# Operand tiles at multiples of 512 bytes and stacked running sums, in a three-block float32 model kernel

## The chip, the cores and the metric

The kernel runs on one core of one Trainium2 chip. The metric is device time in microseconds (us) from launch to end of one execution, median of three runs.

## What is computed

The reference takes x (256 tokens by 1024 features, float32) through three blocks. Every product of weights is a plain float32 product; only what the change touches is cut out here.

```python
# block 1 (twice a half-step FFN around a mixer), d_model 1024, d_ff 2816
x = x + 0.5 * swiglu(rms_norm(x, w), w_gate, w_up, w_down)
x = x + mixer(rms_norm(x, w))        # layer 0: Mamba-2 scan; layer 1: latent attention
x = x + 0.5 * swiglu(...)
# Mamba-2 scan, 32 heads in 8 groups of 4, chunks of 128 tokens
acs = cumsum(dt * a)                 # running sums of the decay exponent
seg = acs[:, None] - acs[None, :]
decay = exp(where(mask, seg, -inf))
y_diag = einsum(C B^T, decay, x * dt)
# block 2: mLSTM, differential attention and retention side by side, an output product each, one
# more product, and a last FFN (w_ffn_in 1024 x 5632, w_ffn_out 2816 x 1024)
```

## The kernel before

The kernel is one hand-ordered program. Each engine has its own stream of instructions, written out in order, with counted semaphores between them; nothing is scheduled by a planner.

**Weights.** They come in blocks of 2048 columns on 128 partitions (1 MB) through three slots. For each block SyncE issues two transfers into `raw` (`load_block`, L293), ScalarE rounds it to the reduced format float32r in `whi` (`split_hi`, L300), and VectorE writes the rest into `wlo = raw - whi` (`split_lo`, L305). Activations are held as such pairs too: `XTh`/`XTl` (one tile `XT`, the two halves side by side), `aTh`/`aTl` for the FFN's inner activations, `last_hi`/`last_lo` for its last chunk, `gTh`/`gTl` after the scan, `cTh`/`cTl` in the latent attention, `HTh`/`HTl` in block 2.

**Products.** A float32 product is three float32r matmuls, hi by hi, hi by lo, lo by hi, added up in PSUM. A matmul instruction of the program has a stationary operand of 128 x 128, which is loaded ahead of it (PEld in the profile), and a moving one of 256 or 512 columns. There are three forms:

- gate and up products (`mul_pairs`, `mul_first_pairs`; L379 and L380): `whi` stationary against both halves of `XT` in one matmul of 512 columns, then `wlo` against `XTh`, 256 columns;
- feature products (`mul_features`, L371 to L373; also L412 to L414): three matmuls of 256 columns, weights stationary;
- natural and output products (`mm3`, L313 to L315): three matmuls of 512 columns with the *activation* as the stationary operand (`XT`, `aTh`, `HTh`, ...) and `whi` or `wlo` moving. The FFN's down product runs 24 of them for each block.

A fourth form, `mul_narrow` (L424 to L426), is that of L371 with a stationary operand of 32 or 4 columns.

In an FFN, TensorE goes through gate, up and down blocks in turn, 11 chunks; the down product of ten chunks reads `aTh`/`aTl`, that of the last one `last_hi`/`last_lo`. There are five FFNs.

**The scan.** `scores(g)` (L786 to L796) works for a group of four heads: three matmuls of the mask (L786) open three PSUM banks, then for each head four matmuls (L793 and L794) spread the head's running sum over 128 partitions: a column of `ident_r`, repeated 128 times, is stationary on 32 partitions, and `acs_hi` or `acs_lo` (in `aTh`, `aTl`, partitions 0 to 31) moves with 256, then with 128 columns. ScalarE makes `decay` of it (L911, L913), VectorE `mix` (L1009), and `outputs(g)` (L809, L812) multiplies. TensorE's order is scores(g+1), outputs(g), a block of the z product (24 matmuls, L313 to L315), scores(g+2), and so on.

**Where tiles lie.** Tiles are laid one after another on each partition, each at a multiple of 32 bytes. In the built program their starts are, modulo 512 bytes:

| tile | before | after the change |
|---|---|---|
| raw, whi, wlo (3 each) | 128 | 0 |
| XT | 128 | 0 |
| cTh, cTl | 384 | 0 |
| aTh, aTl; last_hi, last_lo | 192 | 0 |
| gTh, gTl | 288 | 0 |
| HTh, HTl | 416 | 0 |
| ident_r (stationary of L786, L793, L794) | 128 | 0 |
| masked (moving of L786) | 96 | 480 |

All operand slices of 128 columns start at a whole number of 512 bytes from their tile's start, so they share its remainder.

Of the kernel before, what the change touches and what calls it, by code (L numbers as in the profile page):

```python
# [24 lines left out]
FP32 = mybir.dt.float32  # L25
FP32R = mybir.dt.float32r
# [5 lines left out]
P = 128  # L32
# [34 lines left out]
LAM_INIT = 0.8 - 0.6 * math.exp(-0.3 * 0)  # L67
TRI = 3 * P


# [40 lines left out]
def build(nc, x, positions, norm_w, ffn_w_gate, ffn_w_up, ffn_w_down, ssm_w_in, ssm_conv_w,  # L111
# [5 lines left out]
    with ctx:  # L117
        ctx.enter_context(nc.allow_non_contiguous_dma(reason="small tables and narrow columns"))

        def sb(name, shape, dt=FP32, where=ctx):  # L120
            return where.enter_context(nc.sbuf_tensor(name, shape, dt))

# [97 lines left out]

        raw = [sb(f"raw{s}", [P, BLK]) for s in range(SLOTS)]
        whi = [sb(f"whi{s}", [P, BLK], FP32R) for s in range(SLOTS)]
        wlo = [sb(f"wlo{s}", [P, BLK], FP32R) for s in range(SLOTS)]
        raw_loaded = [sem(f"raw_loaded{s}") for s in range(SLOTS)]
# [4 lines left out]
        xn = sb("xn", [P, NT, DM])  # L229
        XT = sb("XT", [P, KD, 2, SEQ], FP32R)  # L230
        XTh, XTl = XT[:, :, 0, :], XT[:, :, 1, :]
# [4 lines left out]
        ones = sb("ones", [P, SEQ])  # L236
        rows = [sb(f"rows{i}", [P, P]) for i in range(3)]
        cols = [sb(f"cols{i}", [P, P]) for i in range(3)]
# [25 lines left out]
        ff_a = sb("ff_a", [P, NT, FCH])  # L264
        aTh = sb("aTh", [P, 2 * SEQ], FP32R)
        aTl = sb("aTl", [P, 2 * SEQ], FP32R)
        with ExitStack() as gap:
            sb("last_gap", [P, 10240], where=gap)
            last_hi = sb("last_hi", [P, 2 * SEQ], FP32R, where=gap)
            last_lo = sb("last_lo", [P, 2 * SEQ], FP32R, where=gap)  # L270
        stat = sb("stat", [P, NT])
# [430 lines left out]
        ssm_ctx = ExitStack()  # L702
        conv_acc = sb("conv_acc", [P, 2, 2, SEQ])
        hrow = sb("hrow", [SSM_HEADS, 8, SEQ], where=ssm_ctx)
        acs_hi, acs_lo = aTh[0:SSM_HEADS, 0:SEQ], aTl[0:SSM_HEADS, 0:SEQ]
        H_X, H_E, H_LN, H_D, H_Q, H_DT, H_DA, H_ACS = range(8)
# [8 lines left out]
        mix = sb("mix", [P, SSM_R * TRI], where=ssm_ctx)  # L715
        masked = sb("masked", [P, SEQ], FP32R, where=ssm_ctx)
        dxs = sb("dxs", [P, 2, NT, SSM_R * SSM_P], where=ssm_ctx)
        gss = sb("gss", [P, SSM_G, NT], where=ssm_ctx)
# [6 lines left out]
        with ExitStack() as sub:  # L725
            gTh = sb("gTh", [P, D_INNER // P, SEQ], FP32R, where=sub)
            gTl = sb("gTl", [P, D_INNER // P, SEQ], FP32R, where=sub)
        ssm_ctx.close()
# [9 lines left out]
        def ssm_pe(pe):  # L738
# [35 lines left out]
            def scores(g):  # L774
                if g == 0:
                    pe.wait_ge(A["coln"], 1)
                    pe.wait_ge(A["nat"], 8)
                    pe.wait_ge(A["masked"], 1)
                    pe.wait_ge(A["tap"], 16)
                else:  # L780
                    pe.wait_ge(A["e_done"], g)
                    pe.wait_ge(A["m"], g)


                for b, width in ((psG[:, 0, :], SEQ), (psG[:, 1, :], SEQ), (psD[:, 3, :], P)):
                    pe.matmul(b.rearrange("p (r n) -> p r n", n=width), ident_r[:, :],  # L786
                              masked[:, 0:width].unsqueeze(1).to_broadcast([P, 512 // width, width]),
                              start=True, stop=False)
                for r in range(SSM_R):
                    h = g * SSM_R + r  # L790
                    one = ident_r[0:SSM_HEADS, h:h + 1].to_broadcast([SSM_HEADS, P])
                    for o, q0 in ((psG[:, r // 2, (r % 2) * SEQ:(r % 2 + 1) * SEQ], 0), (psD[:, 3, r * P:(r + 1) * P], P)):
                        pe.matmul(o, one, acs_hi[:, q0:SEQ], start=False, stop=False)  # L793
                        pe.matmul(o, one, acs_lo[:, q0:SEQ], start=False, stop=r % 2 == 1 if q0 == 0 else r == 3)  # L794
                pe.matmul(psT[:, 0:SEQ], BC[:, g, 0:P], BC[:, SSM_G + g, :], start=True, stop=True)
                pe.matmul(psT[:, SEQ:TRI], BC[:, g, P:SEQ], BC[:, SSM_G + g, P:SEQ], start=True, stop=True)\  # L796
                  .then_inc(A["b"], 1)
# [272 lines left out]
        with ExitStack() as sub:  # L1070
            cn = sb("cn", [P, NT, QL + KVL], where=sub)
            cTh = sb("cTh", [P, 5, SEQ], FP32R, where=sub)
            cTl = sb("cTl", [P, 5, SEQ], FP32R, where=sub)
        with ExitStack() as sub:
# [440 lines left out]
        GT = sb("GT", [P, NT, DM], where=b2)  # L1515
        HTh = sb("HTh", [P, KD, SEQ], FP32R, where=b2)
        HTl = sb("HTl", [P, KD, SEQ], FP32R, where=b2)
        gain_row = sb("gain_row", [P, DM], where=b2)
# [691 lines left out]
        def _(dve):  # L2210
# [7 lines left out]
            lo_upto(dve, at, 2)  # L2218
            dve.tensor_copy(ident_r[:, :], ident[:, :])
            dve.tensor_scalar(masked[:, :], causal[:, 0:SEQ], -1.0, 2.0 ** 100, ALU.add, ALU.mult).then_inc(A["masked"], 1)  # L2220
            ffn_dve(dve, 0, at)
# [66 lines left out]
```

## Time and profile before

| | |
|---|---|
| median of 3 runs | 1881.09 us (1880.8 to 1882.4) |
| the profiled execution's own time | 1881.35 us |
| its span, first to last instruction | 1879.6 us |
| mean granted TensorE clock | 0.978 |
| busy: PE, PEld, DVE, ACT | 95%, 82%, 62%, 46% |

PE is TensorE's matmuls, PEld its weight loads, DVE VectorE, ACT ScalarE. The duration of a matmul in the profile contains its way through the array, so consecutive ones overlap; what a stream of them costs is read from the distance of their starts. In a timeline row the columns are start, duration (both us), engine, line, operation, out<-in, shapes (stationary, then moving), and how many were merged.

### The profile page before, as it was taken

The numbers are of one execution on the slowest core, as the hardware profiler recorded it, in microseconds if no ns is written. First come the engines' busy times: TensorE is split into PE (matmuls) and PEld (weight loads), VectorE is DVE, ScalarE is ACT, GpSimd is POOL, SyncE is SP. The second block draws the span as 40 slices with busy tenths as digits, with TensorE's granted clock in tenths as the row PEclk, the third lists the DMA queues.
The fourth block names the chain that finished last, engine by engine and source line by source line (L and its number), as shares of the span: only waits on it lengthen the run. The fifth ranks groups of instructions, "written<-read, shape, count | busy, mean of one in ns | idle before, by whom it ended". The sixth has DMA issues, their size and how long they took to land.

```text
span 1879.6 us, 25481 instructions
## 1 busy us (share of the span) xinstructions
PE 1791.7 (95%) x9987; PEld 1544.1 (82%) x9987; DVE 1161.6 (62%) x1288; ACT 863.9 (46%) x1049; POOL 80.2 (4%) x130
## 2 busy tenths in 40 slices
PE   8999999989999999999789999999998799989998
PEld 7888899877888788888678888987886697868887
DVE  6666796555666566666756666865547453566665
ACT  5343656644444444435434433654345444444433
POOL 0000001320000000001000000001000000000000
PEclk9999999989999999999799999999999899999999
DMA  7554464224555545544114555454552264445552
GB/s 252 182 198 160 156 201 135 91 71 154 179 188 191 179 164 194 182 162 146 67 68 157 195 184 185 137 186 144 171 186 84 90 202 157 158 132 192 192 187 89
DMA packets 212803, 298.31 MB, mean 159 GB/s; under 512 B 12341, under 2 KB 168570, under 8 KB 212730
## 3 DMA queue, kind: packets, MB, share of 16 engines
q1 hardware_dynamic: 212730, 297.30, 47.4%
q8 instruction: 51, 0.84, 0.2%
q14 instruction: 22, 0.18, 0.0%
HBM read 296.21 MB, written 1.05 MB: 158 GB/s over the span
## 4 chain that ended last, share of the span: by engine, by line
PE 88%; DVE 6%; ACT 4%; issue 2%; POOL 1%; DMA 0%; POOLq 0%; DVEq 0%; ACTq 0%
PE PS L379 22%; PE PS L313 12%; PE PS L315 11%; PE PS L314 11%; PE PS L380 11%; PE PS L371 4%; PE PS L373 4%; PE PS L372 4%; PE PS L642 1%; ACT whi L300 1%; DVE wlo L305 1%; PE PS L809 1%; DVE x_sb L573 1%; ACT xn L584 1%; PE PS L793 0%
## 5 line engine op out<-in xcount | busy, mean ns | idle before, releaser
L305 DVE TENSOR_TENSOR wlo<-raw,whi 128x2048 fp32r<-128x2048 f32 (+1 forms) x284 | 642.3, 2264 | 267.4 <-ACT whi L300 266.8
L300 ACT ACTIVATE whi<-raw 128x2048 fp32r<-128x2048 f32 (+1 forms) x284 | 536.3, 1889 | 395.4 <-PE PS L380 279.3
L379 PE MATMUL PS<-XT,whi 128*128 128x512 f32 x1760 | 614.7, 393 | 2.9 <-DVE XT L626 2.9
L380 PE MATMUL PS<-XT,wlo 128*128 128x256 f32 x1760 | 492.1, 280 | 0.0
L379 PEld LDWEIGHTS PS<-XT,whi 128*128 128x128 f32 x1760 | 329.5, 187 | 78.3 <-issue 3.7
L380 PEld LDWEIGHTS PS<-XT,wlo 128*128 128x128 f32 x1760 | 332.1, 189 | 2.1
L371 PE MATMUL PS<-XT,whi 128*128 128x256 f32 x608 | 172.7, 284 | 1.2 <-DVE wlo L305 1.2
L373 PE MATMUL PS<-XT,wlo 128*128 128x256 f32 x608 | 172.0, 283 | 0.0
L372 PE MATMUL PS<-XT,whi 128*128 128x256 f32 x608 | 172.0, 283 | 0.0
L315 PE MATMUL PS<-whi,aTl 128*128 128x512 f32 x400 | 158.1, 395 | 0.0
L314 PE MATMUL PS<-wlo,aTh 128*128 128x512 f32 x400 | 158.1, 395 | 0.0
L313 PE MATMUL PS<-whi,aTh 128*128 128x512 f32 x400 | 158.0, 395 | 0.0
L313 PE MATMUL PS<-whi,XT 128*128 128x512 f32 (+2 forms) x384 | 152.2, 396 | 1.3 <-ACT V L1704 1.1
L315 PE MATMUL PS<-whi,XT 128*128 128x512 f32 (+2 forms) x384 | 148.2, 386 | 0.0
L314 PE MATMUL PS<-wlo,XT 128*128 128x512 f32 (+2 forms) x384 | 147.9, 385 | 0.0
L371 PEld LDWEIGHTS PS<-XT,whi 128*128 128x128 f32 x608 | 116.6, 192 | 1.8 <-DVE wlo L305 1.6
L480 ACT ACTIVATE aTh<-ff_a 128x512 fp32r<-128x512 f32 x50 | 31.6, 632 | 187.0 <-PE PS L315 169.2
L372 PEld LDWEIGHTS PS<-XT,whi 128*128 128x128 f32 x608 | 116.6, 192 | 0.1
L373 PEld LDWEIGHTS PS<-XT,wlo 128*128 128x128 f32 x608 | 116.6, 192 | 0.0
L516 DVE TENSOR_REDUCE ff_a<-PS 128x512 f32<-128x1024 f32 x55 | 67.4, 1225 | 77.9 <-PE PS L380 77.9
L508 DVE TENSOR_REDUCE ff_s<-PS 128x512 f32<-128x1024 f32 x55 | 67.3, 1224 | 45.3 <-PE PS L380 45.3
L524 DVE TENSOR_TENSOR aTl<-ff_a,aTh 128x512 fp32r<-128x512 f32 x50 | 34.6, 692 | 92.2 <-ACT aTh L480 92.2
(357 smaller groups left out, 2268.5 us busy)
## 6 DMA issues: line engine op xcount, KB each, us to landing
raw<-in_w_in SPq DMA_DIRECT2D x112, 512.0 KB, 4.4
raw<-in_ffn_w_gate SPq DMA_DIRECT2D x88, 512.0 KB, 4.4
raw<-in_ffn_w_up SPq DMA_DIRECT2D x88, 512.0 KB, 4.4
raw<-in_ffn_w_down SPq DMA_DIRECT2D x88, 512.0 KB, 4.1
raw<-in_ssm_w_in SPq DMA_DIRECT2D x48, 512.0 KB, 4.6
raw<-in_w_ffn_in SPq DMA_DIRECT2D x44, 512.0 KB, 4.4
raw<-in_w_ffn_out SPq DMA_DIRECT2D x22, 512.0 KB, 4.2
raw<-in_ssm_w_out SPq DMA_DIRECT2D x16, 512.0 KB, 4.2
```

The lines of the kernel that those rows point to most:

```text
L300: act.activation(whi[s][:, 0:size], raw[s][:, 0:size], ACT.Copy).then_inc(hi_done, 1)
L305: dve.tensor_tensor(wlo[s][:, 0:size], raw[s][:, 0:size], whi[s][:, 0:size].bitcast(FP32), ALU.subtract).then_inc(lo_done, 1)
L313: pe.matmul(o, lh, rh, start=start, stop=False, **kw)
L314: pe.matmul(o, lh, rl, start=False, stop=False, **kw)
L315: return pe.matmul(o, ll, rh, start=False, stop=stop, **kw)
L371: pe.matmul(o, whi[s][:, sl], XTh[:, k, :], start=(k == 0), stop=False)
L372: pe.matmul(o, whi[s][:, sl], XTl[:, k, :], start=False, stop=False)
L373: m = pe.matmul(o, wlo[s][:, sl], XTh[:, k, :], start=False, stop=(k == KD - 1))
L379: pe.matmul(o, hi, XT[:, k, :, :].rearrange("p a n -> p (a n)"), start=(k == 0), stop=False)
L380: return pe.matmul(o[:, 0:SEQ], lo, XTh[:, k, :], start=False, stop=(k == KD - 1))
L508: dve.tensor_reduce(out=ff_s[:, :, :], in_=halves_of(gate), axis=AX.X, op=ALU.add)\
L516: dve.tensor_reduce(out=ff_a[:, :, :], in_=halves_of(UP), axis=AX.X, op=ALU.add)\
```

## The change

Two things, and what they need:

1. `sb` takes an alignment; `raw`, `whi`, `wlo`, `XT`, `aTh`, `aTl`, `last_hi`, `last_lo`, `gTh`, `gTl`, `cTh`, `cTl`, `HTh`, `HTl` are placed at multiples of `LINE` = 512 bytes. `aTh` and `aTl` are laid right behind `XT`. `rows` (three tiles, read once at the start) become views of `conv_acc`.
2. `acs_hi` and `acs_lo` now lie on partitions 0 to 31 and 32 to 63 of `aTh`. A new small tile `pick` (64 x 32, two identities under one another) is built once on VectorE; a repeated column of it is the stationary operand, and one matmul on 64 partitions takes the place of two on 32.

```diff
+LINE = 512
-        def sb(name, shape, dt=FP32, where=ctx):
-            return where.enter_context(nc.sbuf_tensor(name, shape, dt))
+        def sb(name, shape, dt=FP32, where=ctx, align=32):
+            return where.enter_context(nc.sbuf_tensor(name, shape, dt, align_bytes=align))
...
-        raw = [sb(f"raw{s}", [P, BLK]) for s in range(SLOTS)]
-        whi = [sb(f"whi{s}", [P, BLK], FP32R) for s in range(SLOTS)]
-        wlo = [sb(f"wlo{s}", [P, BLK], FP32R) for s in range(SLOTS)]
+        raw = [sb(f"raw{s}", [P, BLK], align=LINE) for s in range(SLOTS)]
+        whi = [sb(f"whi{s}", [P, BLK], FP32R, align=LINE) for s in range(SLOTS)]
+        wlo = [sb(f"wlo{s}", [P, BLK], FP32R, align=LINE) for s in range(SLOTS)]
...
-        XT = sb("XT", [P, KD, 2, SEQ], FP32R)
+        XT = sb("XT", [P, KD, 2, SEQ], FP32R, align=LINE)
+        aTh = sb("aTh", [P, 2 * SEQ], FP32R, align=LINE)
+        aTl = sb("aTl", [P, 2 * SEQ], FP32R, align=LINE)
...
-        rows = [sb(f"rows{i}", [P, P]) for i in range(3)]
...
-        aTh = sb("aTh", [P, 2 * SEQ], FP32R)
-        aTl = sb("aTl", [P, 2 * SEQ], FP32R)
...
-            last_hi = sb("last_hi", [P, 2 * SEQ], FP32R, where=gap)
-            last_lo = sb("last_lo", [P, 2 * SEQ], FP32R, where=gap)
+            last_hi = sb("last_hi", [P, 2 * SEQ], FP32R, where=gap, align=LINE)
+            last_lo = sb("last_lo", [P, 2 * SEQ], FP32R, where=gap, align=LINE)
...
         conv_acc = sb("conv_acc", [P, 2, 2, SEQ])
+        rows = [conv_acc[:, i // 2, i % 2, 0:P] for i in range(3)]
...
-        acs_hi, acs_lo = aTh[0:SSM_HEADS, 0:SEQ], aTl[0:SSM_HEADS, 0:SEQ]
+        acs = aTh[0:2 * SSM_HEADS, 0:SEQ]
+        acs_hi, acs_lo = acs[0:SSM_HEADS, :], acs[SSM_HEADS:2 * SSM_HEADS, :]
...
+        pick = sb("pick", [2 * SSM_HEADS, SSM_HEADS], FP32R, where=ssm_ctx)
...
-            gTh = sb("gTh", [P, D_INNER // P, SEQ], FP32R, where=sub)
-            gTl = sb("gTl", [P, D_INNER // P, SEQ], FP32R, where=sub)
+            gTh = sb("gTh", [P, D_INNER // P, SEQ], FP32R, where=sub, align=LINE)
+            gTl = sb("gTl", [P, D_INNER // P, SEQ], FP32R, where=sub, align=LINE)
...
-                    one = ident_r[0:SSM_HEADS, h:h + 1].to_broadcast([SSM_HEADS, P])
+                    both = pick[:, h:h + 1].to_broadcast([2 * SSM_HEADS, P])
                     for o, q0 in ((psG[:, r // 2, (r % 2) * SEQ:(r % 2 + 1) * SEQ], 0), (psD[:, 3, r * P:(r + 1) * P], P)):
-                        pe.matmul(o, one, acs_hi[:, q0:SEQ], start=False, stop=False)
-                        pe.matmul(o, one, acs_lo[:, q0:SEQ], start=False, stop=r % 2 == 1 if q0 == 0 else r == 3)
+                        pe.matmul(o, both, acs[:, q0:SEQ], start=False, stop=r % 2 == 1 if q0 == 0 else r == 3)
...
+            dve.tensor_tensor(pick[:, :], ident[0:2 * SSM_HEADS, 0:SSM_HEADS],
+                              ident[0:2 * SSM_HEADS, SSM_HEADS:2 * SSM_HEADS], ALU.add)
```

`cTh`, `cTl`, `HTh` and `HTl` get the same `align=LINE`.

On TensorE the sums of one group of heads stood like this before (PS is PSUM; the three rows of the mask come first; the two heads shown are followed by two alike, then by L795):

```order
1100 L786 MATMUL PS<-masked,ident_r 128x512 x3
1101 L793 MATMUL PS<-aTh,ident_r 128x256
1102 L794 MATMUL PS<-aTl,ident_r 128x256
1103 L793 MATMUL PS<-aTh,ident_r 128x128
1104 L794 MATMUL PS<-aTl,ident_r 128x128
1105 L793 MATMUL PS<-aTh,ident_r 128x256
1106 L794 MATMUL PS<-aTl,ident_r 128x256
1107 L793 MATMUL PS<-aTh,ident_r 128x128
1108 L794 MATMUL PS<-aTl,ident_r 128x128
```

and now, all four heads up to the products of B and C that follow:

```order
1100 L789 MATMUL PS<-masked,ident_r 128x512 x3
1101 L796 MATMUL PS<-aTh,pick 128x256
1102 L796 MATMUL PS<-aTh,pick 128x128
1103 L796 MATMUL PS<-aTh,pick 128x256
1104 L796 MATMUL PS<-aTh,pick 128x128
1105 L796 MATMUL PS<-aTh,pick 128x256
1106 L796 MATMUL PS<-aTh,pick 128x128
1107 L796 MATMUL PS<-aTh,pick 128x256
1108 L796 MATMUL PS<-aTh,pick 128x128
1109 L797 MATMUL PS<-BC 128x256
```

Of the sixteen matmuls of a group eight are left, one of 256 and one of 128 columns for each head; nothing else on TensorE changes its place, and on the other engines only the one instruction that builds `pick` is added.

## Rows read from the trace of the kernel before

**Rows 1.** The page: span, busy times, and the lines of the chain that ended last.

```profile
span 1879.6 us, 25481 instructions
...
PE 1791.7 (95%) x9987; PEld 1544.1 (82%) x9987; DVE 1161.6 (62%) x1288; ACT 863.9 (46%) x1049; POOL 80.2 (4%) x130
...
PE PS L379 22%; PE PS L313 12%; PE PS L315 11%; PE PS L314 11%; PE PS L380 11%; PE PS L371 4%; PE PS L373 4%; PE PS L372 4%; PE PS L642 1%; ACT whi L300 1%; DVE wlo L305 1%; PE PS L809 1%; DVE x_sb L573 1%; ACT xn L584 1%; PE PS L793 0%
```

**Rows 2.** Windows: an FFN chunk; a group of the scan. us; engine busy (instructions); clock; DMA.

```profile
37.30:54.00 16.70, 16.70 (x90) 14.29 (x89) 10.62 (x7) 6.79 (x5) 0.00 (x0) 1.00 0.60 203
337.10:348.80 11.70, 11.70 (x73) 10.19 (x73) 6.80 (x8) 8.30 (x15) 3.09 (x5) 1.00 0.10 37
```

**Rows 3.** The costliest groups, with their counts (L313 stands for L314, L315 too).

```profile
L379 PE MATMUL PS<-XT,whi 128*128 128x512 f32 x1760 | 614.7, 393 | 2.9 <-DVE XT L626 2.9
...
L371 PE MATMUL PS<-XT,whi 128*128 128x256 f32 x608 | 172.7, 284 | 1.2 <-DVE wlo L305 1.2
...
L313 PE MATMUL PS<-whi,XT 128*128 128x512 f32 (+2 forms) x384 | 152.2, 396 | 1.3 <-ACT V L1704 1.1
```

**Rows 4.** The same view, shapes kept apart: L313 by its stationary tile.

```profile
L313 PE MATMUL PS<-whi,aTh 128*128 128x512 f32 x400 | 158.0, 395 | 0.0
...
L313 PE MATMUL PS<-whi,HTh 128*128 128x512 f32 x128 | 51.7, 404 | 3.5 <-issue 3.5
...
L313 PE MATMUL PS<-whi,gTh 128*128 128x512 f32 x64 | 26.8, 418 | 3.2 <-DVE gTl L1026 3.2
```

**Rows 5.** Timeline of PE: XT (128) stationary, 12 matmuls; cTh (384), 40 matmuls.

```profile
305.04 0.39 PE L313 MATMUL PS<-whi,XT 128*128 128x512 f32 x1
...
307.76 0.39 PE L313 MATMUL PS<-whi,XT 128*128 128x512 f32 x1
...
879.31 0.39 PE L313 MATMUL PS<-whi,cTh 128*128 128x512 f32 x1
...
888.38 0.39 PE L314 MATMUL PS<-wlo,cTh 128*128 128x512 f32 x1
```

**Rows 6.** Timeline of PE: aTh (192), a down block; 24 matmuls, then the next block.

```profile
37.32 0.39 PE L313 MATMUL PS<-whi,aTh 128*128 128x512 f32 x1
...
42.92 0.39 PE L379 MATMUL PS<-XT,whi 128*128 128x512 f32 x1
```

**Rows 7.** Timeline of PE: HTh (416) stationary, 12 matmuls from row to row.

```profile
1325.10 0.40 PE L313 MATMUL PS<-whi,HTh 128*128 128x512 f32 x1
...
1327.90 0.40 PE L313 MATMUL PS<-whi,HTh 128*128 128x512 f32 x1
```

**Rows 8.** Timeline of PE: gate and up pairs, 33 pairs from row to row.

```profile
25.18 0.39 PE L379 MATMUL PS<-XT,whi 128*128 128x512 f32 x1
...
36.62 0.39 PE L379 MATMUL PS<-XT,whi 128*128 128x512 f32 x1
```

**Rows 9.** Timeline of PE: feature products (256 columns), 18 matmuls from row to row.

```profile
300.01 0.28 PE L371 MATMUL PS<-XT,whi 128*128 128x256 f32 x1
...
302.17 0.28 PE L371 MATMUL PS<-XT,whi 128*128 128x256 f32 x1
```

**Rows 10.** Timeline of PE: stationary operand of 32 columns, 15 matmuls from row to row.

```profile
211.39 0.28 PE L424 MATMUL PS<-XT,whi 128*32 128x256 f32 x1
...
213.09 0.28 PE L424 MATMUL PS<-XT,whi 128*32 128x256 f32 x1
```

**Rows 11.** Timeline of PE: the running sums of one head in the scan, and the next.

```profile
332.32 0.33 PE L793 MATMUL PS<-aTh,ident_r 32*128 32x256 f32 x1
332.49 0.27 PE L794 MATMUL PS<-aTl,ident_r 32*128 32x256 f32 x1
332.61 0.22 PE L793 MATMUL PS<-aTh,ident_r 32*128 32x128 f32 x1
332.67 0.27 PE L794 MATMUL PS<-aTl,ident_r 32*128 32x128 f32 x1
332.78 0.33 PE L793 MATMUL PS<-aTh,ident_r 32*128 32x256 f32 x1
```

More of the change, by code:

```diff
@@ L1071, in build @@
             cn = sb("cn", [P, NT, QL + KVL], where=sub)
-            cTh = sb("cTh", [P, 5, SEQ], FP32R, where=sub)
-            cTl = sb("cTl", [P, 5, SEQ], FP32R, where=sub)
+            cTh = sb("cTh", [P, 5, SEQ], FP32R, where=sub, align=LINE)
+            cTl = sb("cTl", [P, 5, SEQ], FP32R, where=sub, align=LINE)
         with ExitStack() as sub:
@@ L1515, in build @@
         GT = sb("GT", [P, NT, DM], where=b2)
-        HTh = sb("HTh", [P, KD, SEQ], FP32R, where=b2)
-        HTl = sb("HTl", [P, KD, SEQ], FP32R, where=b2)
+        HTh = sb("HTh", [P, KD, SEQ], FP32R, where=b2, align=LINE)
+        HTl = sb("HTl", [P, KD, SEQ], FP32R, where=b2, align=LINE)
         gain_row = sb("gain_row", [P, DM], where=b2)
```

## The prediction

> **What bounds the kernel now.** I read the page first. Its busy shares put TensorE at 95% of the span, VectorE at 62%, and the chain that ended last is made almost wholly of weight products: L379 and L380 33%, L313 to L315 34%, L371 to L373 12% [rows 1]. The windows say the same stage by stage: in a chunk of the FFN PE is busy 16.70 of 16.70 us at the full clock and VectorE 10.62; in a group of the scan PE 11.70 of 11.70, ScalarE 8.30 and VectorE 6.80 [rows 2]. So a nanosecond taken from a matmul of these stages is taken from the time, and the question is what a matmul costs.
>
> The duration column doesn't tell, since matmuls overlap; the distance of starts in the timeline does. With `XT` stationary, 12 matmuls of 512 columns start within 2.72 us, and with `cTh` 40 within 9.07 us: 226.7 ns each [rows 5]. With `aTh` stationary the same matmul, in the same form, with the same moving tiles, takes 5.60 / 24 = 233.3 ns [rows 6], with `HTh` 2.80 / 12 = 233.3 ns [rows 7]. What these tiles differ in is where they lie: `XT` and `cTh` start at a multiple of 128 bytes, `aTh` and `HTh` don't (remainders 192 and 416 of 512). That is a step of 6.6 ns, and it holds through a whole run of 24 matmuls.
>
> A matmul of 256 columns takes 2.16 / 18 = 120.0 ns [rows 9]. Against the 226.7 ns of 512 columns this makes 106.7 ns for 256 columns and **13.3 ns that don't depend on the columns**. A gate and up pair (512 and 256 columns) takes 11.44 / 33 = 346.7 ns [rows 8], three times 106.7 and twice 13.3. With a stationary operand of only 32 columns the 256-column matmul takes 1.70 / 15 = 113.3 ns [rows 10], so that fixed part falls to 6.6 ns. The fixed part thus comes in steps of 6.6 ns: one with a narrow stationary operand, two with 128 columns from a multiple of 128 bytes, three from another address.
>
> **The change part by part.**
>
> *Misplaced stationary tiles.* `aTh`/`aTl` serve 3 x 400 matmuls, `HTh`/`HTl` 3 x 128, `gTh`/`gTl` 3 x 64 [rows 4], `last_hi`/`last_lo` five times 24: 1,896. All move to remainder 0, which is a multiple of 128 bytes too, so at least the third step should go: 1,896 x 6.6 ns = **12.5 us**. Bounds: nothing, if the address is not what sets these tiles apart; and two steps instead of one, 25 us. I take one step, as [rows 5] against [rows 6, 7] show it, and nothing beyond.
>
> *The other operands.* The 1,760 pairs are 3,520 matmuls, the feature products 3 x 608, those with `XT` stationary 3 x 384 [rows 3]: 6,496 in all, whose operands move from remainder 128 to 0. No fast matmul of this trace has its stationary operand at 0, so the price is open: nothing, since 128 and 384 already cost the same [rows 5]; at best the second step, 6,496 x 6.6 = 43 us; at worst a step more, 43 us lost. I take nothing. The relation of the two operands of each product stays as it was, both at the same remainder.
>
> *The scan.* One head takes 332.78 - 332.32 = 0.46 us before: 0.17, 0.12, 0.06 and 0.11 us for its four matmuls [rows 11]. Left are one of 256 and one of 128 columns, each with its own weight load as now. The nearest rows are those of the second matmul of each kind, 0.12 and 0.11 = 0.23 us, so 0.23 us go for each of 32 heads: **7.4 us**. Bounds: the remaining 256 keeps the 0.17 us of L793, then 0.28 stay and 5.8 us go; or the pair costs no more than 0.113 [rows 10] and 0.06, and 9.2 us go. That the operands fill 64 partitions instead of 32 I price at nothing: matmuls on 128 partitions with a narrow operand run at those 113.3 ns. The gain is real time only if nobody else becomes late. Between the end of one `scores` and the start of the next, PE has `outputs` and the z block to do, which the change leaves alone, and in that time `decay` and `mix` are made now without PE waiting [rows 2]; in the shorter group of 10.8 us ScalarE's 8.30 still fits. What is late next is that chain of decay and mix, and it has the same time as before.
>
> *The rest.* `pick` is one VectorE instruction of 32 columns at the start, in the shadow of the first FFN, where VectorE has 6 us to spare in a chunk [rows 2]; without that cover it would cost its own fraction of a microsecond. The running sum's low half is written by the same instruction to other partitions. The eight small loads of `rows` go to `conv_acc`, at the same place of SyncE's queue, long before the convolution needs it. Nothing for each. No queue is passed by anything, and no wait is added.
>
> *A rule of the skill against the first term.* The rows say that the place of the stationary tile costs 6.6 ns a matmul. The Trainium skill (TensorE: Matmul & The Clock Gate, Step-by-step: what each phase is for) has it that TensorE reads its two operands through independent ports, so that loading the next weights takes nothing from the running matmul. By that rule the first term would be nothing and the sum 7.4 us. The trace disagrees with it at [rows 5] against [rows 6], and I go by the rows.
>
> Sum: 12.5 + 7.4 = 19.9 us off the profiled execution's 1881.35 us gives 1861.4. The median of the three runs is 0.3 us lower, so **1861 us**.
>
> **The rivals.**
>
> *The boundary of 512 bytes itself costs a step.* A stationary operand is 512 bytes long on each partition. At remainder 128 or 384 it reaches over one multiple of 512, at 0 over none, and the narrow operand, which lies within one, has a step less [rows 10]. Then 6,496 + 1,896 matmuls lose another 6.6 ns, 55 us, and the time is **1806 us**. Nothing in the trace speaks against it but that other readings explain the narrow operand as well: its load is over sooner. VectorE's 10.62 us fit into a chunk of 16 us, so nothing would eat it.
>
> *The whole fixed part goes.* Then 8,392 matmuls lose 13.3 ns and 1,896 of them 6.6 more, 124 us; with the scan 131 us, **1750 us**. Against it stands that even the narrow operand keeps 6.6 ns. The Trainium skill (same page, Back-to-back issue gap) gives columns / 2.4 GHz + 2.5 ns for a matmul, 216 ns for 512 columns. The trace shows 227 and 233, and by the page's figure the sum would be some 111 us, 1770 us.
>
> *Only the scan gains.* The 233 ns of `aTh` come from something else than its address, say from the rhythm of these runs. For it: the runs differ in their place in the program too. Against it: `HTh` and `aTh`, in different stages, show the same 233.3, `XT` and `cTh` the same 226.7. **1874 us.**
>
> *Slower: remainder 0 is a worse place.* Both operands now start at the same remainder and at a round address; if the weight load and the moving stream then ask for the same piece of memory more often, 6,496 matmuls gain a step, 43 us, and the 1,896 stay at 233 ns: 1881 + 43 - 7.4 = **1917 us**. It decides from 7.4 us / 6,496 = 1.1 ns a matmul on. For it: the address matters at all, and no row shows this one. Against it: the two are at one common remainder already (128) and that is the fastest case there is.
>
> *The change doesn't do what it says* for part of the tiles, or the scan's gain is lost to its chain of decay and mix: 1869 us without the latter.
>
> **How the numbers follow.** Forecast 0.47; the boundary 0.27; the whole fixed part 0.05; only the scan 0.10; slower 0.05; the rest (one of the terms off, between 1865 and 1881) 0.06. The predicted time is that of the likeliest case. The range reaches from 1800, the boundary case with 6 us of room, to 1875, the scan alone; outside lie the two extreme cases and part of the rest, and the boundary case where it gives more. A measurement of this kernel can tell about 0.2%, 3.8 us. All cases but the slower one and a sliver of the rest are faster by more: faster 0.90, same 0.05, slower 0.05.
>
> **What would show it.** In the timeline of the changed kernel, the 24 matmuls of a down block in 5.44 us instead of 5.60, and `HTh` runs at 226.7 ns; pairs still at 346.7 and feature products at 120.0 ns; a head of the scan in 0.23 us; PE still busy through the scan's windows. The prediction is wrong if the pairs move: 333 ns would be the boundary, 320 the whole fixed part, 360 the slower case. If down blocks stay at 5.60 us, the address was not the cause.

## The result, and the profile after

| | before | after |
|---|---|---|
| median of the runs | 1881.32 us (1880.66 to 1882.44, 6 runs) | 1873.81 us (1871.75 to 1875.61, 6 runs) |
| ratio, after to before | | 0.9952, 95% interval 0.9942 to 0.9962 |
| profiled execution, span | 1881.35 us, 1879.6 us | 1875.61 us, 1873.8 us |

The kernel is faster, by 7.5 us of the medians, 7 to 11 us by the interval. The forecast was 20 us. 1873.81 us is also what it gave for the rival in which only the scan gains, but by coincidence: the account below has a gain of 8.9 us from the placement and a loss of 8.5 us beside it. The page of the changed kernel, span, busy times and the lines of the chain that ended last:

```profile
span 1873.8 us, 25354 instructions
...
PE 1783.9 (95%) x9923; PEld 1537.9 (82%) x9923; DVE 1162.0 (62%) x1289; ACT 864.6 (46%) x1049; POOL 80.3 (4%) x130
...
PE PS L379 22%; PE PS L313 12%; PE PS L315 11%; PE PS L314 11%; PE PS L380 11%; PE PS L371 4%; PE PS L373 4%; PE PS L372 4%; ACT whi L300 1%; PE PS L642 1%; DVE wlo L305 1%; PE PS L811 1%; DVE x_sb L573 1%; ACT xn L584 1%; PE PS L1178 0%
...
L379 PE MATMUL PS<-XT,whi 128*128 128x512 f32 x1760 | 622.5, 398 | 2.9 <-DVE XT L626 2.9
...
L313 PE MATMUL PS<-whi,aTh 128*128 128x512 f32 x400 | 157.2, 393 | 0.0
```

Against [rows 1] there are 64 matmuls less (two for each of 32 heads), and TensorE is still 95% busy. The group L379 hints at the trouble: its mean rose from 393 to 398 ns, while that with `aTh` stationary fell from 395 to 393 [rows 3, 4]. Only the distances of starts say what that means. The timeline of PE in the changed kernel, the beginning of 32 gate and up pairs of an FFN chunk, their end, the down block of 24 matmuls behind them and the next 32 pairs:

```profile
43.00 0.39 PE L379 MATMUL PS<-XT,whi 128*128 128x512 f32 x1
43.23 0.28 PE L380 MATMUL PS<-XT,wlo 128*128 128x256 f32 x1
43.34 0.40 PE L379 MATMUL PS<-XT,whi 128*128 128x512 f32 x1
43.57 0.28 PE L380 MATMUL PS<-XT,wlo 128*128 128x256 f32 x1
43.69 0.40 PE L379 MATMUL PS<-XT,whi 128*128 128x512 f32 x1
43.93 0.28 PE L380 MATMUL PS<-XT,wlo 128*128 128x256 f32 x1
44.05 0.40 PE L379 MATMUL PS<-XT,whi 128*128 128x512 f32 x1
...
54.29 0.40 PE L313 MATMUL PS<-whi,aTh 128*128 128x512 f32 x1
...
59.80 0.39 PE L379 MATMUL PS<-XT,whi 128*128 128x512 f32 x1
...
71.08 0.40 PE L313 MATMUL PS<-whi,aTh 128*128 128x512 f32 x1
```

Here 32 pairs take 54.29 - 43.00 = 11.29 us, 352.8 ns a pair and no longer the 346.7 of [rows 8]. The first pairs follow each other at 0.34, 0.35, 0.36 us: a rhythm of three steps (in ns 340 at the entry, then 349, 350 and 361 over and over). All 45 runs of 32 pairs in the FFNs' loops take 11.29 us; before, all 45 took 11.10. The down block takes 59.80 - 54.29 = 5.51 us, where the forecast had 5.44 and [rows 6] 5.60. So the chunk, 16.70 us in [rows 2], is now 11.29 + 5.50 = 16.79 us.

With `HTh` stationary, the starts of the 1st, 4th and 13th matmul of one run of the changed kernel:

```profile
1314.93 0.39 PE L313 MATMUL PS<-whi,HTh 128*128 128x512 f32 x1
1315.61 0.39 PE L313 MATMUL PS<-whi,HTh 128*128 128x512 f32 x1
...
1317.65 0.39 PE L313 MATMUL PS<-whi,HTh 128*128 128x512 f32 x1
```

That is 2.72 us for 12, 226.7 ns each, against 233.3 in [rows 7]: as forecast. And three heads of the scan, each row beginning with the first matmul of its head (a row joins matmuls of the same line that overlap):

```profile
331.00 0.39 PE L796 MATMUL PS<-aTh,pick 64*128 64x256 f32 x2
331.22 0.55 PE L796 MATMUL PS<-aTh,pick 64*128 64x256 f32 x3
331.45 0.39 PE L796 MATMUL PS<-aTh,pick 64*128 64x256 f32 x2
```

A head takes 0.23 us where it took 0.46 [rows 11]. That too is as forecast.

A further stretch differs, which the change doesn't touch: the attention of the middle block. Windows over the same work, each us, busy time by engine, clock, DMA: first the changed kernel, then the changed kernel profiled a second time:

```profile
911.20:959.20 48.00, 45.04 (x224) 37.87 (x224) 27.34 (x90) 21.04 (x63) 0.00 (x0) 0.75 0.21 67
```

```profile
913.12:957.96 44.84, 42.64 (x223) 35.55 (x222) 27.20 (x90) 20.20 (x62) 0.00 (x0) 0.80 0.22 71
```

The granted clock is 0.75 in the first and 0.80 in the second: TensorE stayed at the lower of its two levels (1.2 GHz) for 23.9 us in the first trace, and 3.1 us of the profiled execution went there. The two traces of the kernel before have the short stretch, at 0.80. As the second row has it too, this is not a part of the change.

The account of the profiled execution, in us: running sums of the scan -7.3; the 50 down blocks 275.0 against 279.9, -4.9; `HTh`, `gTh`, `last_hi` -4; pairs in the loops 45 x (11.29 - 11.10) = +8.5; first pairs of the five FFNs (22.38, 22.68, 22.68, 22.68, 22.69 before; 22.70, 22.27, 22.68, 22.26, 22.27 after) -0.9; attention +3.1. The sum is -5.5, the span fell by 5.8. Without what differs from one execution to the next (attention and first pairs) it is -7.7, beside the 7.5 us of the medians.

### The profile page after: what moved, and what is told of

Read it like the earlier page. It is cut to its first block, busy times and chain, and to the rows that moved or that the text cites. A ratio compares the mean times of both kernels' runs of the same rounds, so it can differ in the third digit from the quotient of the medians.

```text
span 1873.8 us, 25354 instructions
## 1 busy us (share of the span) xinstructions
PE 1783.9 (95%) x9923; PEld 1537.9 (82%) x9923; DVE 1162.0 (62%) x1289; ACT 864.6 (46%) x1049; POOL 80.3 (4%) x130
## 4 chain that ended last, share of the span: by engine, by line
PE 87%; DVE 6%; ACT 4%; issue 2%; POOL 1%; DMA 0%; POOLq 0%; DVEq 0%; ACTq 0%
PE PS L379 22%; PE PS L313 12%; PE PS L315 11%; PE PS L314 11%; PE PS L380 11%; PE PS L371 4%; PE PS L373 4%; PE PS L372 4%; ACT whi L300 1%; PE PS L642 1%; DVE wlo L305 1%; PE PS L811 1%; DVE x_sb L573 1%; ACT xn L584 1%; PE PS L1178 0%
## 5 line engine op out<-in xcount | busy, mean ns | idle before, releaser
L379 PE MATMUL PS<-XT,whi 128*128 128x512 f32 x1760 | 622.5, 398 | 2.9 <-DVE XT L626 2.9
L379 PEld LDWEIGHTS PS<-XT,whi 128*128 128x128 f32 x1760 | 330.5, 188 | 84.4 <-issue 3.7
L313 PE MATMUL PS<-whi,aTh 128*128 128x512 f32 x400 | 157.2, 393 | 0.0
L315 PE MATMUL PS<-whi,aTl 128*128 128x512 f32 x400 | 156.5, 391 | 0.0
L314 PE MATMUL PS<-wlo,aTh 128*128 128x512 f32 x400 | 156.0, 390 | 0.0
L313 PE MATMUL PS<-whi,XT 128*128 128x512 f32 (+2 forms) x384 | 152.0, 396 | 1.3 <-ACT V L1706 1.1
L315 PE MATMUL PS<-whi,XT 128*128 128x512 f32 (+2 forms) x384 | 147.7, 385 | 0.0
L314 PE MATMUL PS<-wlo,XT 128*128 128x512 f32 (+2 forms) x384 | 147.7, 385 | 0.0
L315 PEld LDWEIGHTS PS<-whi,aTl 128*128 128x128 f32 x400 | 75.1, 188 | 17.2
```

The costliest lines, as they stand in the source:

```text
L313: pe.matmul(o, lh, rh, start=start, stop=False, **kw)
L314: pe.matmul(o, lh, rl, start=False, stop=False, **kw)
L315: return pe.matmul(o, ll, rh, start=False, stop=stop, **kw)
L379: pe.matmul(o, hi, XT[:, k, :, :].rearrange("p a n -> p (a n)"), start=(k == 0), stop=False)
```

## The experiments

Fourteen runs were made, in groups of four, four, four and two; the last three repeat kernels that had run. The time of the kernel before was taken in each: 1881.00 us in the first group, 1882.41 in the second, 1883.07 in the third, 1883.80 (one run) in the fourth, so ratios compare better than medians across groups. Distances below are those of the two operands' start addresses modulo 256 bytes: of the stationary tile from `whi` and `wlo`, which move. In the kernel before `XT` and `cTh` are at 0 (226.7 ns), `aTh` at +64, `HTh` at +32 and `gTh` at +160 or -96 (233.3 ns each; for `gTh` 2.80 us for 12, from 450.30 to 453.10); before the experiments I had read these as addresses.

**Scan only.** The kernel before with the stacked running sums and `pick`, every tile at its old place.

```diff
...
-        acs_hi, acs_lo = aTh[0:SSM_HEADS, 0:SEQ], aTl[0:SSM_HEADS, 0:SEQ]
+        acs = aTh[0:2 * SSM_HEADS, 0:SEQ]
+        acs_hi, acs_lo = acs[0:SSM_HEADS, :], acs[SSM_HEADS:2 * SSM_HEADS, :]
...
-                        pe.matmul(o, one, acs_hi[:, q0:SEQ], start=False, stop=False)
-                        pe.matmul(o, one, acs_lo[:, q0:SEQ], start=False, stop=r % 2 == 1 if q0 == 0 else r == 3)
+                        pe.matmul(o, both, acs[:, q0:SEQ], start=False, stop=r % 2 == 1 if q0 == 0 else r == 3)
...
```

> The kernel before with the stacked sums alone, no tile aligned. Both theories (the rhythm of the gate and up pairs is handed over by the down products ahead of them; or remainder 0 is itself a slower place for the pairs) expect 7.4 us less than before, 1874 us, the 32 pairs of an FFN chunk at 11.10 us and its 24 down matmuls at 5.60 us, as before. If the whole gain of the change is the scan's, this equals the changed kernel within 1 us.

Measured: 1875.44 us (1873.93 to 1877.29), ratio 0.9970 (0.9958 to 0.9982). Pairs 11.10 and down blocks 5.60 us, as before; from the first mask product to the first product with `gTh` 7.2 us less. The scan's term stands by itself, and the pairs' slow rhythm doesn't come from it. Against the changed kernel's 0.9952 all placement together is worth 0.2%, some 3 us, but the two intervals just overlap, and the terms of the traces (-4.9, -4 and +8.5) leave only 0.4 us. Which of the two is nearer isn't shown.

**`aTh`, `aTl` at +64.** The changed kernel, these two alone shifted.

```diff
-        aTh = sb("aTh", [P, 2 * SEQ], FP32R, align=LINE)
-        aTl = sb("aTl", [P, 2 * SEQ], FP32R, align=LINE)
+        sb("shift", [P, 16], align=LINE)
+        aTh = sb("aTh", [P, 2 * SEQ], FP32R)
+        aTl = sb("aTl", [P, 2 * SEQ], FP32R)
```

> The changed kernel, with aTh and aTl moved to remainder 64 and all else at 0. Handed-over rhythm: down products go back to 5.60 us a chunk, and the pairs behind them to 11.10 us from 11.29, so 45 chunks gain 0.09 us each, 4 us, 1870 us. Slower place: the pairs keep 11.29 us and the down products lose their gain, 45 x 0.10, 1878 us.

Measured: 1871.96 us (1869.65 to 1872.84), ratio 0.9948 (0.9934 to 0.9961), so the same as the changed kernel within the intervals (the profiled execution was 4.3 us shorter than that of the changed kernel, the ratio gives under 1 us): its down blocks lost what aligning had brought (5.60 us), and its pairs were back at 11.10 us although `XT` and `whi` lie at 0. Pairs that are slower at address 0 are thereby ruled out. In the timeline, pairs from 42.90 to 54.00, down block to 59.59:

```profile
42.90 0.40 PE L380 MATMUL PS<-XT,whi 128*128 128x512 f32 x1
...
54.00 0.39 PE L314 MATMUL PS<-whi,aTh 128*128 128x512 f32 x1
...
59.59 0.40 PE L380 MATMUL PS<-XT,whi 128*128 128x512 f32 x1
```

**Moving tiles at 64.** The changed kernel with `raw`, `whi`, `wlo`, `XT`, `aTh`, `aTl` at 64; `HTh`, `gTh`, `cTh` and `last_hi` stay at 0, which is now -64 from `whi`.

```diff
-        raw = [sb(f"raw{s}", [P, BLK], align=LINE) for s in range(SLOTS)]
+        sb("shift", [P, 16], align=LINE)
+        raw = [sb(f"raw{s}", [P, BLK]) for s in range(SLOTS)]
...
```

> The changed kernel, with raw, whi, wlo, XT, aTh, aTl all at remainder 64 (HTh, gTh, cTh, last_hi stay at 0, so they are now 64 bytes off whi). If the step of 6.6 ns depends on how the two operands of a matmul lie to each other, products of XT and aTh with whi take 226.7 ns and features 120.0 as in the changed kernel, those of HTh, cTh and last_hi 233.3. If it depends on the address of the stationary operand by itself, XT and aTh products take 233.3 ns, features 126.7, and those of HTh, cTh and last_hi 226.7; the time is then some 45 us longer, 1918 us.

Measured: 1878.11 us (1876.84 to 1880.14), ratio 0.9981 (0.9972 to 0.9990). `XT` and `aTh`, with `whi` at one remainder that is no multiple of 128, run at 226.7 ns, and tiles at 0 don't. Twelve matmuls with `HTh` stationary:

```profile
1317.83 0.39 PE L314 MATMUL PS<-whi,HTh 128*128 128x512 f32 x1
...
1320.57 0.39 PE L314 MATMUL PS<-whi,HTh 128*128 128x512 f32 x1
```

They take 2.74 us, and so do twelve with `cTh` stationary (876.95 to 879.69): 229 ns each, where the expectation had 233.3. So what counts is the distance of the two operands, not the address of the stationary one. Pairs 11.29 and down blocks 5.50 us here, as in the changed kernel. Of the 4.5 us by which the profiled span is longer than the changed kernel's, 2.8 lie ahead of the first down block, where this execution had a stretch of 3.4 us at the lower clock that the other hadn't; the 229 ns account for under 2.

**Four distances.** The changed kernel with `HTh` at 128, `gTh` at 256, `last_hi` at 384 and `cTh` at 64, `whi` at 0.

```diff
...
+        sb("shift_h", [P, 32], where=b2, align=LINE)
-        HTh = sb("HTh", [P, KD, SEQ], FP32R, where=b2, align=LINE)
+        HTh = sb("HTh", [P, KD, SEQ], FP32R, where=b2)
...
```

> The changed kernel with HTh, HTl at remainder 128, gTh, gTl at 256, last_hi, last_lo at 384 and cTh, cTl at 64; whi and wlo stay at 0. If a multiple of 128 bytes is enough, HTh, gTh and last_hi products all take 226.7 ns. If the two operands must lie a multiple of 256 bytes apart, HTh and last_hi take 233.3 and gTh 226.7. cTh takes 233.3 under both.

Measured: 1880.38 us in one run (before 1881.00). Twelve matmuls each with `HTh`, `gTh` and `cTh` stationary in its timeline:

```profile
1317.65 0.40 PE L314 MATMUL PS<-whi,HTh 128*128 128x512 f32 x1
...
1320.44 0.39 PE L314 MATMUL PS<-whi,HTh 128*128 128x512 f32 x1
```

```profile
420.81 0.39 PE L314 MATMUL PS<-whi,gTh 128*128 128x512 f32 x1
...
423.53 0.39 PE L314 MATMUL PS<-whi,gTh 128*128 128x512 f32 x1
```

```profile
874.59 0.39 PE L314 MATMUL PS<-whi,cTh 128*128 128x512 f32 x1
...
877.39 0.39 PE L314 MATMUL PS<-whi,cTh 128*128 128x512 f32 x1
```

At a distance of 128 a matmul takes 2.79 / 12 = 232.5 ns, at 256 226.7, at 64 233.3; `last_hi` at 384, a distance of 128 modulo 256, took 2.80 / 12 = 233 (232 to 233 in its other runs). A multiple of 128 is not enough, a multiple of 256 is; one of 512 brings no more. Pairs were at 11.29 and down blocks at 5.50 us.

**`aTl` alone at 64.** The changed kernel, `aTh` left at 0.

```diff
         aTh = sb("aTh", [P, 2 * SEQ], FP32R, align=LINE)
-        aTl = sb("aTl", [P, 2 * SEQ], FP32R, align=LINE)
+        sb("shift", [P, 16])
+        aTl = sb("aTl", [P, 2 * SEQ], FP32R)
```

> The changed kernel with aTl alone at remainder 64, aTh at 0. A down triple is then two matmuls of 226.7 ns and one of 233.3, so 24 take 5.49 us or a little less. Handed-over rhythm: the last matmul ahead of the pairs has the displaced tile, as in the run with both tiles at 64, and the pairs should go back to 11.10 us a chunk. If they stay at 11.29, the last matmul alone doesn't set the rhythm.

Measured: 1871.19 us, one run (before 1882.41). Down blocks take 5.54 us (5.49 was expected), pairs 11.10 us in all 45 loops. One misplaced tile in the run ahead is enough to change the rhythm of the 32 pairs behind it, whose own operands are untouched.

**Two k together.** The changed kernel, `mul_pairs` alone: 512, 512, 256, 256 columns.

```diff
-                for k in range(KD):
-                    sl = slice(k * 2 * P + c * P, k * 2 * P + (c + 1) * P)
-                    m = mul_pair(pe, banks[:, c, :], whi[s][:, sl], wlo[s][:, sl], k)
+                for k0 in range(0, KD, 2):
+                    for k in (k0, k0 + 1):
+                        ...
+                        pe.matmul(banks[:, c, :], whi[s][:, sl], XT[:, k, :, :]..., start=(k == 0), stop=False)
+                    for k in (k0, k0 + 1):
+                        ...
+                        m = pe.matmul(banks[:, c, 0:SEQ], wlo[s][:, sl], XTh[:, k, :], start=False, stop=(k == KD - 1))
```

> The changed kernel, with the matmuls of two pairs of mul_pairs regrouped as 512, 512, 256, 256 columns; the same work. If the slow rhythm belongs to the alternation of 512 and 256 columns, two pairs take 2 x 226.7 + 2 x 120.0 = 693.3 ns and a chunk 11.09 us from 11.29, 45 x 0.2 = 9 us less than the changed kernel, 1865 us. If it belongs to what went ahead, a chunk stays at 11.29 us and the time at 1874 us.

Measured: 1867.17 us (1865.78 to 1868.41), ratio 0.9913 (0.9896 to 0.9929). The chunk in its timeline:

```profile
44.79 0.39 PE L390 MATMUL PS<-XT,whi 128*128 128x512 f32 x1
...
55.93 0.40 PE L313 MATMUL PS<-whi,aTh 128*128 128x512 f32 x1
...
61.38 0.39 PE L390 MATMUL PS<-XT,whi 128*128 128x512 f32 x1
```

The same 64 matmuls take 11.14 us (11.09 was expected), and the down block behind them 5.45: here it all but comes to the forecast's 5.44. The chunk is 16.59 us instead of 16.79.

**`aTh`, `aTl` at -64.** The changed kernel with these at 448.

```diff
+        sb("shift", [P, 112], align=LINE)
-        aTh = sb("aTh", [P, 2 * SEQ], FP32R, align=LINE)
-        aTl = sb("aTl", [P, 2 * SEQ], FP32R, align=LINE)
+        aTh = sb("aTh", [P, 2 * SEQ], FP32R)
+        aTl = sb("aTl", [P, 2 * SEQ], FP32R)
```

> The changed kernel with aTh, aTl at remainder 448, 64 bytes below whi instead of above. The 24 down matmuls take 24 x 229.0 = 5.50 us, as the run with everything at 64 showed for HTh, cTh, last_hi at that distance. What the pairs behind do is open: 11.10 us (then 1865 us, 45 x 0.19 less than the changed kernel) if only the meeting of two aligned runs leads to the slow rhythm, 11.29 us (1874 us) otherwise.

Measured: 1873.12 us (1871.81 to 1875.02), ratio 0.9943 (0.9927 to 0.9959). Down blocks 5.50 us, 229 ns a matmul, the price that -64 had with the other tiles. The pairs were mixed: 26 loops of 11.29 us and 19 of 11.10. One kernel, with one placement, shows both rhythms. They are not mixed at random. The first FFN's nine loops are all slow; in the four others slow and fast loops take turns, and each loop of 11.10 us is followed by one of 11.29. Two loops from the third FFN, a slow one and the fast one behind it, with the down block between them:

```profile
699.43 0.39 PE L380 MATMUL PS<-XT,whi 128*128 128x512 f32 x1
...
710.72 0.40 PE L314 MATMUL PS<-whi,aTh 128*128 128x512 f32 x1
...
716.23 0.39 PE L380 MATMUL PS<-XT,whi 128*128 128x512 f32 x1
...
727.33 0.39 PE L314 MATMUL PS<-whi,aTh 128*128 128x512 f32 x1
```

The down blocks between the loops have the same operands at the same places every time. So their placement alone doesn't set the rhythm behind them: here it also goes with the rhythm of the pairs ahead of them.

**Aligned, with nothing at 0.** The kernel before, `aTh` and `aTl` laid behind `XT`, which puts them at 128 like `whi`; the scan as it was.

```diff
         XT = sb("XT", [P, KD, 2, SEQ], FP32R)
+        aTh = sb("aTh", [P, 2 * SEQ], FP32R)
+        aTl = sb("aTl", [P, 2 * SEQ], FP32R)
...
-        aTh = sb("aTh", [P, 2 * SEQ], FP32R)
-        aTl = sb("aTl", [P, 2 * SEQ], FP32R)
```

> The kernel before, with one thing changed: aTh and aTl are laid behind XT and so lie at remainder 128, that of whi and XT. Handed-over rhythm: the down products fall to 5.50 us a chunk and the pairs rise to 11.29, as in the changed kernel though nothing lies at 0; 45 x 0.09 = 4 us slower than before, 1885 us. If the slow pairs belong to remainder 0: down 5.44 to 5.50, pairs 11.10, 1874 to 1877 us.

Measured: 1888.50 us (1884.93 to 1892.53), ratio 1.0029 (1.0013 to 1.0044): aligning the most used tiles by themselves makes the kernel slower. In its timeline pairs from 44.97, down block from 56.26, next pairs from 61.76:

```profile
44.97 0.39 PE L379 MATMUL PS<-XT,whi 128*128 128x512 f32 x1
...
56.26 0.40 PE L313 MATMUL PS<-whi,aTh 128*128 128x512 f32 x1
...
61.76 0.39 PE L379 MATMUL PS<-XT,whi 128*128 128x512 f32 x1
```

All 45 loops at 11.29 us, all down blocks at 5.50: 8.5 us lost and 4.9 gained, 3.6 us net, which the interval (2 to 8 us) holds. The pairs' operands are where they were when the pairs took 11.10.

**Regrouped, without the placement.** The scan-only kernel with the regrouping of two k, same edit as above.

> The stacked scan with every operand at its old place, and mul_pairs regrouped (512, 512, 256, 256 columns over two k at a time). Theory (the gain of the regrouped kernel is made of two separate things: no slow rhythm, and aligned tiles): here the tiles are misplaced, so down blocks stay at 5.60 us and HTh, gTh, last_hi at 233 ns, while the chunk's pairs take 11.14 us, as regrouped ones did before; the loops' pairs were already fast, so the regrouping brings nothing and the time is about 1876 (scan alone 1875.4 plus 45 x 0.04 us). Rival (the regrouping itself is what gains, whatever the places): 1868 or less. The difference to the regrouped kernel with aligned tiles, 0.15 x 50 + 4 = 11 us by the first theory minus what varies, is what the alignment alone is worth.

Measured: 1876.89 us (1874.14 to 1879.76), ratio 0.9966 (0.9952 to 0.9979). Down blocks 5.60, pairs 11.15 us. The regrouping brings nothing where no slow rhythm is to be cured. Against the regrouped kernel with placed tiles, 0.9966 - 0.9913 = 0.53% or 10 us is what placement is worth with the rhythm out of the way (down blocks 7.5 us and the other placed tiles 4 by the traces).

**Only the entry regrouped.** The changed kernel, of each run of eight k the first two regrouped.

```diff
...
-                for k in range(KD):
+                for ks in [(0, 1)] + [(k,) for k in range(2, KD)]:
...
```

> The changed kernel with only the first two k of each run of eight regrouped (512, 512, 256, 256), the other six in pairs as ever. Theory (the slow rhythm is a phase taken over from the run ahead and kept by the strict alternation of 512 and 256 columns): breaking the alternation once per eight pairs lets the pairs fall into the fast rhythm, loops of 32 pairs 11.10 to 11.15 us, time 1868 to 1870. Rival (address 0 or the alternation by itself makes pairs slow): the unchanged pairs stay at 353 ns, loops 11.24 to 11.29 us, time 1873.

Measured: 1867.24 us (1864.62 to 1870.37), ratio 0.9922 (0.9907 to 0.9937); loops 11.18 us, outside what either theory gave. Inside them the second half of a block (`c` = 1) runs its six pairs at 346.7 ns, the first half its six at 350, 361, 349. So a break like this one decides which rhythm the pairs behind it take, but it doesn't always lead to the fast one. The down block came to 5.45 us.

**All eight k together.** The changed kernel, all 512-column matmuls of a half ahead of its 256-column ones, the first block likewise over its two halves.

```diff
...
-                for k in range(KD):
+                for ks in [range(KD)]:
...
```

> The changed kernel with all eight k of 512 columns ahead of all eight of 256 in mul_pairs, and the two halves' 512 ahead of their 256 in mul_first_pairs. Theory (a matmul of 512 costs 226.7 and one of 256 columns 120.0 ns whenever no slow rhythm forms; changes of length cost a few ns): loops of 32 pairs 11.10 to 11.14 us, first blocks of 64 pairs 22.2 to 22.3 us in all five FFNs, time 1865 to 1867. Rival (a run of 256-column matmuls with 128-column weights is bound by its loads): loops above 11.3 us, time over 1875.

Measured: 1864.80 us (1863.96 to 1868.79), ratio 0.9910 (0.9896 to 0.9923), the lowest median of all, though its interval doesn't tell it from two k together. Loops 11.15 us, down blocks 5.47, the five first blocks 22.50 and four times 22.41 (a little above what was expected; they were 22.27 in the fast rhythm and 22.68 in the slow one).

**The kernel before, once more.**

> The kernel before, unchanged, profiled once more. All other traces show the stretch at half clock in the attention stage 23.9 us or longer, the first trace of before 20.5 us. Theory (its length varies from run to run and has nothing to do with the change): between 20 and 28 us here, the windows of the attention stage 45 to 49 us, and the other stages the same to 0.1 us. Rival (the kernel before has the shorter stretch by its timing): 20.5 us again.

Measured: 1881.11 us. Loops 11.10, down blocks 5.60. The attention stage takes 44.89 us at a clock of 0.80, as in the first trace, so the variation that I expected wasn't seen in this kernel. The expectation was also wrong about the other traces: those of two k together and of the kernel before with `aTh` at 128 have the stretch of 20.5 us as well. Three first blocks took 22.27 us where the first trace had 22.68: that rhythm does vary between executions of one kernel.

**The changed kernel, once more.** The longer stretch at the lower clock had shown in the changed kernel, in the scan alone and in five more, not in the others, so whether it belonged to the change was open.

> The changed kernel once more, unchanged. Attention in the middle block took 48.0 us at clock 0.75 in its first trace, 44.8 to 44.9 at 0.80 in both traces of before, but also 44.8 in the kernel with two k together, which holds the whole change. Theory A (how long the stretch at the lower clock lasts differs from one execution to the next): another length than 48.0 us here, between 45 and 49. Theory B (it follows from when the kernel gets there, which its timing fixes): 48.0 us again, to 0.3 us. Under both the loops' pairs are at 11.29 us, all 45, and down blocks at 5.50.

Measured: 1875.69 us, loops 11.29, down blocks 5.50, attention 44.84 us at 0.80 (the second of the two windows above). Theory B is refuted. The first blocks took 23.83 us (with a stretch at the lower clock in it) and four times 22.27, where the first trace had 22.70, 22.27, 22.68, 22.26 and 22.27.

**The scan alone, once more.**

> The scan-only kernel once more, unchanged. Its first trace had 49.2 us at 0.72 in the attention stage. Theory A (differs between executions): between 45 and 49, not 49.2. Theory B (fixed by the kernel's timing): 49.2 us again. Under both the pairs in the loops are at 11.10 and down blocks at 5.60 us.

Measured: 1875.98 us, loops 11.10, down blocks 5.60. Window of the attention stage in the first trace of this kernel, and in this one:

```profile
908.10:957.30 49.20, 46.53 (x224) 39.36 (x224) 27.32 (x90) 21.04 (x63) 0.00 (x0) 0.72 0.20 65
```

```profile
912.31:957.15 44.84, 42.64 (x223) 35.54 (x222) 27.19 (x90) 20.20 (x62) 0.00 (x0) 0.80 0.22 71
```

49.2 us at 0.72, then 44.8 at 0.80, of one kernel: the length of the stretch differs from execution to execution.

## Why the prediction was wrong

- **What bounds the kernel** was right: TensorE is at 95% before and after, and every term below is a term of TensorE.
- **The scan**, 7.4 us: right in kind and size (7.2 alone, 7.3 in the change, and the 1875.44 us of the scan alone). What was named as late next, decay and mix, did not become late: TensorE is busy 11.70 of 11.70 us in the window 337.10 to 348.80 of the changed kernel too.
- **Misplaced tiles**, 1,896 x 6.6 = 12.5 us: the price was about right for 696 of them (`HTh`, `gTh`, `last_hi`: 4 us together, 4.6 forecast). For the 1,200 with `aTh` or `aTl` it was mis-sized. The steady distance did fall to 226.7 ns, but a down block took 5.50 and not 5.44 us, since its first triples after the pairs took 711, 691, 697 and 684 ns before they settled at 680. That is 4.9 instead of 7.9 us. Behind regrouped pairs the block took 5.45.
- **The reason given** for that price failed: the remainder of 128. What matters is the distance between the two operands, by the kernels with the moving tiles at 64 and with four distances: 226.7 ns at a multiple of 256, 229 at -64, 232 to 233 at 128, 233.3 at +32, +64 and -96. The change was unharmed by this, because all its tiles went to one remainder. The rival of the 512-byte boundary rested on the same reading and fell with it: no pair fell to 333 ns. Nor did any fall to the 320 of the case in which the whole fixed part goes.
- **The other operands**, "I take nothing", with pairs still at 346.7 ns: this is the step that failed. The pairs rose to 352.8 ns, +8.5 us in the loops. Of the 12.4 us that were missing from the forecast's 19.9 these are the largest part; the mis-sized down blocks are 3.0. The pairs' own addresses did not do it, so the slower rival's mechanism (a worse place at 0) is refuted too: with `XT` and `whi` at 0 they ran at 346.7 when `aTl` alone lay elsewhere, and with both at their old place they ran at 352.8 when `aTh` and `aTl` were aligned. The alternation of 512 and 256 columns has two steady rhythms with identical operands; moving only the tiles of the run ahead put all 45 loops into one or the other, and a loop stays in its rhythm through 32 pairs. I had counted the pairs as untouched because the relation of their own operands stayed as it was, and asked nothing of the neighbour I was making faster. [Rows 6 and 8] had no sign of it; the evidence in the trace of before was in the first blocks of the five FFNs, where 64 pairs of the same form took 22.68 us four times out of five, against 22.2 at 346.7 ns. I had only measured pairs at 25.18 to 36.62 us, in the one faster block (22.38 us). A slow one in the kernel before, from 467.02 to 489.71 us:

```profile
467.02 0.47 PE L379 MATMUL PS<-XT,whi 128*128 128x512 f32 x1 [0.20 <-DVE XT L626]
...
489.71 0.39 PE L313 MATMUL PS<-whi,aTh 128*128 128x512 f32 x1
```

- **The Trainium skill's rule** of two independent read ports (TensorE: Matmul & The Clock Gate, Step-by-step: what each phase is for), by which loading weights takes nothing from the running matmul, would have made the placement worth nothing. The traces disagree with that: with the pairs regrouped placement is worth 10 us, and moving `HTh` and `whi` against each other takes the distance of starts from 226.7 to 229 or 232.5 ns. They don't show whether it is the weight load that holds the running matmul up. Going by the rows was sound.
- **The rival in which only the scan gains** had the right time for the wrong reason. Its mechanism, that the 233.3 ns of `aTh` come from something else than its place, is refuted by the runs with shifted tiles; its 1874 us were met because 8.9 us gained by placement and 8.5 us lost by the pairs nearly cancel.
- **Attention**, not in the forecast: +3.1 us in the profiled execution. It came and went between two executions of the changed kernel, and of the scan-only kernel (48.0 and 44.8, 49.2 and 44.8 us), so it is no part of the change. What sets it stays open.

Open is how the two rhythms come about inside TensorE. The runs show that the run ahead has a part in selecting one, and that alternation keeps it up; they don't show what is carried over. The place of that run's tiles is not all of it: with `aTh` and `aTl` at -64 fast and slow loops take turns behind identical down blocks, and the first blocks of the FFNs change between 22.27 and 22.68 us from one execution of the kernel before to the next. That a distance of 256 does as well as one of 0 modulo 512 was shown for two tiles, `gTh` with four distances and `cTh` in the kernel before.

## What to carry to other kernels

In a stream like this one (float32r, a new stationary tile for each matmul) give the two operands the same start address modulo 256 bytes, and read the price from the distance of starts, not from the duration column. After such a change look at the neighbours of what became faster as well: a gain of 0.10 us in one run of matmuls was returned as 0.19 us in the next. Where products of unequal length alternate, group those of one length; it took 0.15 us off a chunk's pairs and 0.05 off the block behind them, and with aligned tiles the kernel went from 0.9952 to 0.9913 of the time before.

## What the runs showed of the hardware that I had not expected

- Distance of the two operands' addresses, at full clock, 512 columns, 128-column stationary tile: 226.7 ns (multiple of 256), 229 (-64), 232 to 233 (128), 233.3 (+32, +64, -96). With two of the three products of a triple at 0 and one at +64 the mean is 231, so one misplaced product of three costs 13 of the 20 ns that all three cost.
- Two steady rhythms of the pair of 512 and 256 columns: 346.7 ns and 353.3 ns (349, 350, 361), both within one execution of one kernel (19 and 26 loops), in four of its five FFNs in turn. The first also appears as alternating 343 and 350.
- Regrouped, a chunk's 64 matmuls take 11.14 (two k) to 11.15 us (eight k), more than 32 x 346.7 ns = 11.09. The number of changes of length doesn't explain the difference: a chunk has 32 of them with two k together and 8 with eight.
